# RMS norms of a bf16 encoder trunk: squares of a block added on GpSimd in fp32, one fp32 matmul with ones for eight in bf16

### Which function is being tuned?

```python
D_MODEL, BATCH, SEQ, DEPTH, D_FF = 1024, 16, 2048, 2, 2816

def rmsnorm(x, g):
    x32 = x.astype(jnp.float32)
    y = x32 * lax.rsqrt(jnp.mean(x32 * x32, axis=-1, keepdims=True) + RMS_EPS)
    return (y * g.astype(jnp.float32)).astype(x.dtype)

def reference(x, norm_mix, norm_ffn, w_qkv_a, w_out_a, sink_a, w_qkv_b, w_out_b,
              w_gate, w_up, w_down, norm_final):
    for i in range(DEPTH):
        h = rmsnorm(x, norm_mix[i])
        j = i // 2
        if i % 2 == 0:
            x = x + window_gqa_sink(h, w_qkv_a[j], w_out_a[j], sink_a[j])
        else:
            x = x + dilated_mixture_attention(h, w_qkv_b[j], w_out_b[j])
        h = rmsnorm(x, norm_ffn[i])
        x = x + swiglu(h, w_gate[i], w_up[i], w_down[i])
    return rmsnorm(x, norm_final)
```

### What was edited?

A norm with a gap of at least one ("wide") writes its squares in fp32 into four places of `A` that belong to its block (two chunks of bf16 make one of fp32). GpSimd adds squares 1 to 7 into the place of square 0, one after the other; squares 1 to 7 go round three places, so from chunk 4 on a square waits for the add three chunks back. One fp32 matmul with a 128x128 matrix of fp32 ones then takes the place of the eight in bf16. Norms with a gap of zero (the very first, and the very last block's final norm) stay as they were. The gaps of the norms squared on ScalarE become longer, and the first head pair's projections of the dilated attention come in another order.

```diff
@@ -249,13 +249,16 @@
 
     def norm(self, nid, si, tb, engine, gap, burst=8):
 
+
         for c in range(8):
-            yield ("square", (nid, si, tb, c), tb, c, engine)
+            yield ("square", (nid, si, tb, c), tb, c, engine, gap > 0)
+            if c and gap:
+                yield ("add_square", (nid, si, tb, c), tb, c)
         for _ in range(gap):
             yield None
         bank = self.bank()
-        for c in range(8):
-            yield ("sumsq", (nid, si, tb, c), bank, c)
+        for c in range(8) if not gap else (7,):
+            yield ("sumsq", (nid, si, tb, c), bank, c, gap > 0)
         r = self.rs
         self.rs += 1
         yield ("rstd", (nid, si, tb), r, bank)
@@ -358,12 +361,12 @@
             yield from self.rest(self.q0(si, 0))
         else:
             yield from self.rest(self.around(itertools.chain(self.kv0(si, 0), self.q0(si, 0)),
-                                             self.final(si - 1, 3, "act", 3), self.norm(0, si, 1, "act", 3)))
+                                             self.final(si - 1, 3, "act", 4), self.norm(0, si, 1, "act", 4)))
         yield from self.rest(self.around(self.kv0(si, 1), self.some(norm2, 4)))
         self.use_banks([6, 7])
         yield from self.attention0(si, self.stream0(si, norm2), 56)
         self.use_banks(range(8))
-        yield from self.rest(self.around(self.out0(si, 3), self.norm(2, si, 2, "act", 3)))
+        yield from self.rest(self.around(self.out0(si, 3), self.norm(2, si, 2, "act", 5)))
 
     def some(self, gen, n):
 
@@ -402,14 +405,14 @@
 
     def ffn(self, l, si):
         self.use_banks(range(8))
-        yield from self.rest(self.around(self.gates(l, si, 0), self.norm(2 + l, si, 3, "act", 3)))
+        yield from self.rest(self.around(self.gates(l, si, 0), self.norm(2 + l, si, 3, "act", 4)))
         yield from self.rest(self.downs(l, si, 0, 0, 4))
         yield from self.rest(self.gates(l, si, 1))
         yield from self.rest(self.downs(l, si, 1, 0, 1))
         for tb in range(1, 4):
-            others = [self.norm(1, si, tb - 1, "act", 3), self.spill(si, tb - 1)] if l == 0 else [self.final(si, tb - 1, "act", 3)]
+            others = [self.norm(1, si, tb - 1, "act", 5), self.spill(si, tb - 1)] if l == 0 else [self.final(si, tb - 1, "act", 5)]
             if l and tb == 3 and si + 1 < self.n_seq:
-                others = [self.norm(0, si + 1, 0, "act", 1), self.final(si, 2, "act", 2)]
+                others = [self.norm(0, si + 1, 0, "act", 3), self.final(si, 2, "act", 3)]
             yield from self.rest(self.around(self.downs(l, si, 1, tb, tb + 1), *others))
         if l and si + 1 == self.n_seq:
             yield from self.rest(self.final(si, 3, "act", 0))
@@ -438,13 +441,12 @@
         yield None
 
     def projections(self, si, j):
-        for g in range(3):
-            order = [(k, tb) for k in range(3) for tb in range(4)]
-            if j == 0 and g == 0:
-
-                order = [(k, tb) for k in range(3) for tb in range(3)] + [(k, 3) for k in range(3)]
-            for k, tb in order:
-                yield from self.project(si, j, g, k, tb)
+        order = [(g, k, tb) for g in range(3) for k in range(3) for tb in range(4)]
+        if j == 0:
+
+            order.sort(key=lambda o: o[0] == 2 or o[2] == 3 or o[:2] == (1, 2))
+        for g, k, tb in order:
+            yield from self.project(si, j, g, k, tb)
         yield from self.release(9)
 
     def outproj(self, si, part, tb):
@@ -503,7 +505,7 @@
         self.use_banks(range(8))
         for g in (2, 1, 0):
             yield from self.tables1(si, 0, g)
-        yield from self.rest(self.around(self.projections(si, 0), self.norm(1, si, 3, "act", 3)))
+        yield from self.rest(self.around(self.projections(si, 0), self.norm(1, si, 3, "act", 5)))
         self.use_banks([6, 7])
         yield from self.attention1(si, self.final1(si))
         self.use_banks(range(8))
@@ -547,12 +549,14 @@
         self.RD = sb("RD", [128, 512], F32)
         self.RING = sb("RING", [128, NSLOT, 1024], BF16)
         self.ONES = sb("ONES", [128, 128], BF16)
+        self.ONES32 = sb("ONES32", [128, 128], F32)
         self.D1 = sb("D1", [128, 1152], BF16)
         self.TB = sb("TB", [128, 2304], BF16)
         self.D0 = sb("D0", [128, 384], BF16)
         self.GAINS = sb("GAINS", [128, 40], F32)
         self.ESINK = sb("ESINK", [128, 8], F32)
         self.EPST = sb("EPST", [128, 1], F32)
+        self.A32 = self.A[:].rearrange("p c t -> p (c t)").bitcast(F32).rearrange("p (c t) -> p c t", c=8)
         self.PT = sb("PT", [128, NPT, 2, 512], BF16)
         self.PSB = es.enter_context(nc.psum_tensor("ps", [128, 8, 512], F32))
         self.PS = [self.PSB[:, i, :] for i in range(8)]
@@ -615,6 +619,11 @@
 
     def x(self, tb, c):
         return self.xT[:, tb, c, :]
+
+    def square_place(self, tb, c):
+
+        place = 0 if c == 0 else 1 + (c - 1) % 3
+        return self.A32[:, 2 * place:2 * place + 2, 256 * tb:256 * tb + 256]
 
 
 
@@ -657,6 +666,7 @@
             dve.wait_ge(self.s_dve, ("c", step))
 
         nc.vector.memset(self.ONES[:], 1.0).then_inc(*up())
+        nc.vector.memset(self.ONES32[:], 1.0).then_inc(*up())
         nc.vector.memset(self.EPST[:], EPS).then_inc(*up())
         dve.wait_ge(self.s_iota, "d0")
         for io, n, thr, dst in ((io_d1, 1152, 64, self.D1[:]), (io_d0, 384, 128, self.D0[:])):
@@ -728,16 +738,29 @@
             pool.wait_ge(self.s_tile, self.newest)
             nc.gpsimd.dma_start(out=self.WD[fi], in_=self.wts[self.wd_index[("d", l, f)]]).then_inc(
                 *self.s_wd[fi].up((l, si, f), 16))
-        elif kind == "square" and step[-1] == "pool":
-            _, event, tb, c, _ = step
-            self.square_waits(pool, event)
-            x = self.x(tb, c)
-            nc.gpsimd.tensor_tensor(out=self.A[:, c, TS[tb]], in0=x, in1=x, op=ALU.mult).then_inc(*self.s_pool.up(("square", event)))
+        elif kind == "square" and step[4] == "pool":
+            _, event, tb, c, _, wide = step
+            self.square_waits(pool, event, wide)
+            x = self.x(tb, c).rearrange("p (a t) -> p a t", a=2)
+            nc.gpsimd.tensor_tensor(out=self.square_place(tb, c), in0=x, in1=x, op=ALU.mult).then_inc(
+                *self.s_pool.up(("square", event)))
             self.square_done[event] = (self.s_pool, ("square", event))
-
-    def square_waits(self, queue, event):
+        elif kind == "add_square":
+            _, event, tb, c = step
+            if c == 1:
+                pool.wait_ge(*self.square_done[event[:3] + (0,)])
+            else:
+                pool.wait_ge(self.s_pool, ("add_square", event[:3] + (c - 1,)))
+            pool.wait_ge(*self.square_done[event])
+            out = self.square_place(tb, 0)
+            nc.gpsimd.tensor_tensor(out=out, in0=out, in1=self.square_place(tb, c), op=ALU.add).then_inc(
+                *self.s_pool.up(("add_square", event)))
+
+    def square_waits(self, queue, event, wide):
 
         nid, si, tb, c = event
+        if wide and c >= 4:
+            queue.wait_ge(self.s_pool, ("add_square", event[:3] + (c - 3,)))
         queue.wait_ge(self.s_x[tb], (si, tb))
         if (tb, c) in self.x_added:
             queue.wait_ge(self.s_dve, self.x_added[tb, c])
@@ -768,13 +791,19 @@
             self.A_free[tb] = (kind if kind != "gate" else "up", step[1])
 
         if kind == "sumsq":
-            _, event, bank, c = step
-            if c == 0:
+            _, event, bank, c, wide = step
+            tb = event[2]
+            if wide:
                 self.open_bank(bank)
-            pe.wait_ge(*self.square_done[event])
-            tb = event[2]
-            nc.tensor.matmul(PS[bank][:, :], self.ONES[:, :], A[:, c, TS[tb]], start=(c == 0), stop=(c == 7)).then_inc(
-                *self.s_tile.up(("sumsq", event)))
+                pe.wait_ge(self.s_pool, ("add_square", event))
+                nc.tensor.matmul(PS[bank].rearrange("p (a t) -> p a t", a=2), self.ONES32[:, :], self.square_place(tb, 0),
+                                 start=True, stop=True).then_inc(*self.s_tile.up(("sumsq", event)))
+            else:
+                if c == 0:
+                    self.open_bank(bank)
+                pe.wait_ge(*self.square_done[event])
+                nc.tensor.matmul(PS[bank][:, :], self.ONES[:, :], A[:, c, TS[tb]], start=(c == 0), stop=(c == 7)).then_inc(
+                    *self.s_tile.up(("sumsq", event)))
             self.A_free[tb] = self.newest_sumsq = ("sumsq", event)
         elif kind in ("q0", "k0", "q1", "k1"):
             event = step[1]
@@ -940,11 +969,15 @@
     def scalar_program(self, step):
         nc, act, PS = self.nc, self.act, self.PS
         kind = step[0]
-        if kind == "square" and step[-1] == "act":
-            _, event, tb, c, _ = step
-            self.square_waits(act, event)
-            nc.scalar.activation(out=self.A[:, c, TS[tb]], in_=self.x(tb, c), func=AF.Square).then_inc(
```

(10 more changed lines are left out.)

### Where does the old version spend its time?

One profiled execution on the slowest core, in us unless ns is written; L12 is line 12 of the kernel. 1 busy time (PEld: TensorE's weight loads), 2 busy tenths in 40 slices (PEclk: granted clock), 3 DMA queues, 4 the chain that ended last, 5 costly groups with the idle time before them and its releaser, 6 DMA issues.

```text
span 4033.3 us, 70766 instructions; the slowest of 8 cores (4026.7 to 4033.3 us)
## 1 busy us (share of the span) xinstructions
PE 3826.2 (95%) x28480; PEld 1941.3 (48%) x28480; DVE 1494.1 (37%) x2478; ACT 1256.3 (31%) x1858; POOL 328.0 (8%) x546
## 2 busy tenths in 40 slices
PE   5888999999999999999988799999999999999998
PEld 2333444466565653444443344444665656444444
DVE  4463221333333355122354632224333333542214
ACT  4653101323333343101256521112233333431012
POOL 2011101000000000101020110000000000001000
PEclk9999999999999999999999899999999999999999
DMA  4203313122121122414322042231221221223122
GB/s 115 30 4 52 57 21 56 53 35 30 28 30 28 30 59 42 61 16 61 100 84 32 1 63 45 33 55 50 33 30 28 30 30 28 64 42 55 22 35 84
DMA packets 72605, 176.56 MB, mean 44 GB/s; under 512 B 8288, under 2 KB 8288, under 8 KB 69728
## 3 DMA queue, kind: packets, MB, share of 16 engines
q0 software_dynamic: 66816, 121.66, 20.6%
q1 hardware_dynamic: 5472, 50.36, 3.5%
HBM read 268.46 MB, written 25.17 MB: 73 GB/s over the span
## 4 chain that ended last, share of the span: by engine, by line
PE 89%; DVE 4%; ACT 3%; issue 3%; DVEq 0%; ACTq 0%; POOL 0%; POOLq 0%
PE ps L856 29%; PE ps L787 19%; PE ps L867 15%; PE ps L883 9%; PE ps L918 2%; PE ps L844 2%; PE ps L933 2%; PE ps L898 2%; DVE A L1073 2%; PE ps L776 2%; PE ps L922 1%; PE ps L830 1%; PE ps L834 1%; PE ps L814 1%; ACT PT L980 1%
## 5 line engine op out<-in xcount | busy, mean ns | idle before, releaser
L856 PE MATMUL ps<-A,RING 128*128 128x512 bf16 x5632 | 1223.7, 380 | 14.5 <-DVE xT L1121 8.7
L856 PEld LDWEIGHTS ps<-A,RING 128*128 128x128 bf16 x5632 | 551.8, 98 | 685.1 <-issue 25.6
L787 PE MATMUL ps<-A,RING 128*128 128x512 bf16 x3712 | 855.8, 382 | 15.1 <-DVE A L1073 15.1
L867 PE MATMUL ps<-SCR 128*128 128x512 bf16 x2816 | 611.2, 379 | 0.0
L1038 ACT ACTIVATE PT<-ps 128x512 bf16<-128x512 f32 x352 | 210.1, 597 | 1276.3 <-PE ps L856 1276.2
L1130 DVE TENSOR_TENSOR SCR<-ps,PT 128x512 bf16<-128x512 f32 x352 | 243.1, 692 | 969.5 <-PE ps L856 937.3
L787 PEld LDWEIGHTS ps<-A,RING 128*128 128x128 bf16 x3712 | 344.9, 98 | 455.6 <-issue 82.8
L724 POOL DMA_DIRECT2D RING<-wts x376 | 199.5, 537 | 3318.0 <-PE ps L856 1294.9
L867 PEld LDWEIGHTS ps<-SCR 128*128 128x128 bf16 x2816 | 275.6, 98 | 332.2
L1061 DVE TENSOR_TENSOR xT<-ps,xT 128x512 f32<-128x512 f32 x320 | 218.4, 690 | 461.1 <-PE ps L867 387.0
L1011 ACT ACTIVATE PT<-ps 128x1024 bf16<-128x1024 f32 (+2 forms) x320 | 307.7, 963 | 246.8 <-PE ps L898 246.6
(11 more groups left out here) (69 smaller groups left out, 2246.2 us busy)
## 6 DMA issues: line engine op xcount, KB each, us to landing
RING<-wts POOLq DMA_DIRECT2D x376, 256.0 KB, 4.8
SCR<-wts POOLq DMA_DIRECT2D x88, 256.0 KB, 8.2
xT<-xin SPq DMA_DIRECT2D x8, 2048.0 KB, 10.2
xs<-xT SPq DMA_DIRECT2D x4, 2048.0 KB, 6.7
xT<-xs SPq DMA_DIRECT2D x4, 2048.0 KB, 13.8
yout<-xT SPq DMA_DIRECT2D x4, 2048.0 KB, 7.3
yout<-xT SPq DMA_DIRECT2D x16, 512.0 KB, 3.1
GAINS<-gains SPq DMA_DIRECT2D x1, 20.0 KB, 1.6
```

Of the source, the lines that this page charges most:

```text
L787: mm = nc.tensor.matmul(PS[bank][:, :], unit(n, kc), A[:, kc, TS[tb]], start=(kc == 0), stop=(kc == 7))
L856: mm = nc.tensor.matmul(PS[bank][:, :], unit(u, kc), A[:, kc, TS[tb]], start=(kc == 0), stop=(kc == 7))
L867: mm = nc.tensor.matmul(PS[bank][:, :], self.WD[f - f0][:, 128 * oc:128 * oc + 128], self.aT[f - f0][:, TS[tb]], start=(f == f0), stop=(f ...
```

### How fast was the old version?

| | |
|---|---|
| time, median of 3 | 4038.11 us (4037.89 to 4616.92) |
| the profiled execution | 4034.43 us, span 4033.3 us |
| cores | 4026.7 to 4033.3 us, granted clock 0.983 to 0.985 |
| TensorE busy | 3826.2 us, 95% of the span |
| VectorE, ScalarE, GpSimd busy | 1494.1, 1256.3, 328.0 us |
| TensorE's share of the chain that ended last | 89% |
| TensorE waiting for ScalarE's squares | 26.7 us, 15 times, longest 20.3 us |
| TensorE waiting for VectorE's scales | 15.1 us in projections, 2 times, longest 12.7 us |

### Faster or slower?

Slower: a run takes 3.0% more time than it did.

| | before | after |
|---|---|---|
| median | 4038.47 us | 4198.98 us |
| ratio to before | | 1.0296, 95% interval 1.0159 to 1.0433 |
| cores of the profiled execution | 4026.7 to 4033.3 us | 4122.7 to 4196.5 us |
| TensorE busy, slowest core | 3826.2 us | 3891.6 us |
| GpSimd busy, slowest core | 328.0 us | 685.1 us |

The kernel became slower, by 99 us in the executions of 4137.75 and 4138.30 us. The median lies 60 us above the two lowest times because in some executions pairs of cores had a lower granted clock for a while: in the profiled one 0.81, for 437 us on cores 2 and 3 and for 138 us on cores 4 and 5. What follows explains the 99 us and reads core 0 (4122.7 us), which had none of that; what sets off the rest stays open.

A forecast was written before the change was run, and what follows sets the result against it. It took TensorE, busy 95% of the span, to bound the kernel. Its terms: -33 (matmuls) + 12 (change of sequence) + 3 (end) + 4 (slower VectorE) - 4 (order, shorter norms) = -18, about 4020 us; range 3998 to 4042.

The forecast's parts named there:

- In the FFN's down and gate stages the longer gaps cover it. They do not at the change of sequence.: Longer gaps hide the add chain in FFN down and gate stages, but not between sequences, where 12 us are charged.
- a sum that it had itself put at 10 us: In each wide norm, the GpSimd sum is ready about 10 us after the norm's first square.
- 12 us for the change of sequence: Where one sequence follows another, sums come after TensorE needs them (near 2042 against 2037); charged 12 us.
- An fp32 matmul costs four bf16 ones, 0.86 us: In 38 norms, one fp32 matmul takes four bf16 passes, 0.86 us; bounds one and eight, saving 0 to 1.5 us each.
- all 33 us lie on the path: Across 38 norms, 0.87 us saved each takes 33 us off TensorE, all where nothing else is late.
- The longer gaps cost nothing but 3 us at the end: At the end, block 2's final norm comes two steps later; its 5.38 us on VectorE collide with last adds: 3 us.
- the new order of the projections and the shorter norms: Projections' new order and shorter norms before a wait: a credit of 4 us.
- 4 us for VectorE slowed beside GpSimd, in the windowed attention: In windowed attention, where TensorE waits for VectorE and ScalarE, eight scales take 8.52 us against 5.38; charged 4 us.
- The strongest way to the other side, 4057 us: The fp32 matmul costs as much as the eight replaced; slower add chain and port contention remain: about 4057 us.

### Why was the prediction wrong?

It forecast 4020 us, slightly faster; the kernel is 2.5 to 4% slower, with 4138 us in its two lowest executions and a median of 4198.98. The main cause is the chain of 266 GpSimd adds: with the adds alone left out, and everything else of the change kept, the kernel takes 4044.66 us, 93 less than 4138. With adds on a spare tile that nobody waits for it takes 4074.94 us, so some 30 of the 93 us are their load beside VectorE. The other 63 or so are waits for the sums, with the lower clock that follows: on core 0 TensorE waited 70 us for late sums, and its time at the lower of its two usual clocks (granted 0.5, 1.2 GHz) grew from 132 to 205 us. The remaining 6 us are the swap of the matmuls (-26) and the longer gaps (+33).

- **"In the FFN's down and gate stages the longer gaps cover it. They do not at the change of sequence."** This step, on where TensorE's other work is long enough to hide the adds, failed by what it left out. Its list of places skipped the dilated attention's output projection, where the gap (the pieces of other work before the sum) stayed at 4 and a piece is four matmuls. That is 16 x 0.216 = 3.5 us after a block's last matmul, and 32 matmuls, 7 us, from one sum to the next, against a sum that it had itself put at 10 us and that took 16.3. That stage grew from 44 to 68 us, twice. With its six norms alone put back on bf16 the kernel took 4096.34 us, 42 less.
- **12 us for the change of sequence.** Right place, under half the size. Putting back its five norms as well gave another 27.5 us (4068.82). TensorE waited 26.2 us for four sums there, and the second sequence's start grew from 41.4 to 62.4 us. How these 27.5 us divide between the late sums, the late scales behind them and the lower clock was not measured.
- **An fp32 matmul costs four bf16 ones, 0.86 us.** Right: in the down stage the work after one starts 0.86 us later. The Trainium skill's page FP8 and Floating Point Precision, section TensorE Precision Notes, says that true fp32 makes four passes through the array; 4 x 0.216 us agrees. But the claim that all 33 us lie on the path held only in part: the swap alone, with no adds and the old gaps, gives about 26 (4012 against 4038 us). One matmul can't start before the last square, where eight took squares as they came: it waited 17.2 us for them on core 4, where the eight waited 6.9.
- **The longer gaps cost nothing but 3 us at the end.** Only the end was right: the tail grew by 2.2 us. The prediction even credited the new order of the projections and the shorter norms with 4 us. The gaps and the new order alone, on the kernel before, cost 33 us (4071 against 4038), and the stretch with the new order took no more and no less (714.2 and 713.7 us against 713.9 and 713.8), so the gaps cost it. A later sum moves eight scales of 5.38 us to the end of the stage, in front of residual adds that the next stage waits for.
- **4 us for VectorE slowed beside GpSimd, in the windowed attention.** The effect was seen, its price and place were not. The windowed attention hardly changed (243.6 and 241.0 us against 241.9 and 242.8). With adds that nobody waits for, the output projection of the dilated attention paid 22 us of a total of 30. In the changed kernel eight scales take 9.43 us there instead of 5.39, and the next block's residual adds stand behind them. The Trainium skill's GPSIMD Engine Reference, section Specifications, says that GpSimd shares its SBUF interfaces with VectorE and that instructions with two SBUF inputs contend. The traces agree: scales (two SBUF tensors) go from 0.79 to 1.05 us in the mean, residual adds (one operand in PSUM) stay at 0.69.
- **The strongest way to the other side, 4057 us, blamed the fp32 matmul.** With the swap's gain put at nothing it is 4038 + 12 + 3 + 4, and leaves the credit of 4 us out. It named the chain and the contention only as rests, and so had no large number for them. It should have been computed per stage: cover (pieces x matmuls x 0.216 us) against chain.

What stays open: why pairs of cores were granted 0.81 of full clock for up to 437 us in the middle of dense work, and whether the change makes that likelier. With the adds left out and the old gaps, cores 0 and 1 had it too, for 136 and 152 us, and the kernel before shows raised times of 4054 to 4061 us beside its 4038. No run here separates the two.

### What carries over to other kernels?

Work moved off the busiest engine onto a slow serial chain is free only where the work woven in between is longer than the chain. Compute this cover for every call place in microseconds, not in pieces, because a piece here is 4, 8, 11 or 16 matmuls. A longer gap is no free cover either (it cost 33 us here): look at what the delayed work then stands in front of, in the queue of the engine that does it. And a single consumer of a whole set gives up the overlap that several partial consumers had.

### What did the runs show of the hardware?

- GpSimd's fp32 add of 128x512 takes 1.27 us away from VectorE's scales and 1.47 us from one to the next in a chain, and up to 1.67 us beside the scales. Eight scales go from 5.39 us to 9.43 beside four adds, and not evenly: four take 0.74 us each, as without adds, and four take 1.74 to 1.76, one for each of the four adds. Residual adds, with one operand in PSUM, run beside GpSimd's adds at the 0.6 us each that they take alone. The scales of that stretch (ns, shortest, median, longest):

```profile
L1106 DVE SCALAR_TENSOR_TENSOR A<-xT,GAINS,SCR x8: 739/1243/1760, 1542.4 to 1551.1; 128x512 bf16<-128x512 f32 x8
```

- An fp32 matmul of 128x512 with 128x128 weights is two records of 592 ns at full clock and 0.86 us of TensorE's time.
- Waits of 2.4 to 9.8 us, one behind another, took the granted clock from 0.95 to 0.77 of full speed over a stage, in stretches at the lower level of 1.2 GHz.
- Beside that there is another state, neither half nor full. On cores 2 and 3 the granted clock stayed at 0.81 through dense matmul work without a wait, for up to 137 us on end, where cores 0 and 1 had 1.00 with the same instructions: 383 matmul records in 100 us for 456. The row of core 3, then that of core 0 (us, busy of PE, PEld, DVE, ACT, POOL, granted clock, DMA share, GB/s):

```profile
375.00:475.00 100.00, 100.00 (x383) 41.41 (x382) 16.59 (x24) 14.33 (x24) 11.65 (x22) 0.81 0.44 61
```

```profile
375.00:475.00 100.00, 99.53 (x456) 45.31 (x464) 20.06 (x29) 17.31 (x29) 13.28 (x25) 1.00 0.52 71
```
